# RWKV stage of a hybrid decoder layer: key norm by logarithm and exponential on full tiles, with reordered gate pieces, state copies and reloads

### What does this kernel compute?

```python
def rwkv7_mix(s, prev, S0, p):
    xs = s + (s_prev - s) * p['rw_mu']
    r, k, v, wd, ad = jnp.split(xs, SHIFT_SPLITS, axis=-1)
    w = -jax.nn.softplus(-(p['rw_w0'] + jnp.tanh(wd) @ p['rw_w2']).astype(F32)) - 0.5
    decay = jnp.exp(-jnp.exp(w))
    a = jax.nn.sigmoid((p['rw_a0'] + ad @ p['rw_a2']).astype(F32))
    kk = kf * p['rw_kk'].reshape(RW_HEADS, RW_HD)
    kk = kk * lax.rsqrt(jnp.sum(kk * kk, axis=-1, keepdims=True) + 1e-12)   # the key norm, per head of 64
    kf = kf * (1.0 + (a_h - 1.0) * p['rw_ka'].reshape(RW_HEADS, RW_HD))

    def step(S, inp):
        sa = jnp.einsum('bhij,bhj->bhi', S, kk_t)
        S = (S * w_t[:, :, None, :] - sa[..., None] * b_t[:, :, None, :]
             + v_t[..., None] * k_t[:, :, None, :])
        return S, jnp.einsum('bhij,bhj->bhi', S, r_t)

    S_T, o = lax.scan(step, ...)
    o = ((o - mean) * lax.rsqrt(var + GN_EPS)) * p['rw_gn_g'] + p['rw_gn_b']  # the output norm, per head
    return o + bonus, S_T

# around it: merged = g_a*(o_a @ w_oa) + g_b*(o_b @ w_ob) + g_c*(o_c @ w_oc);  y = x + merged @ w_out
```

### What was edited?

- The sums of squares are taken with the full block matrix of ones, so they come out already spread over all 64 rows of a head, 128x512; `1/sqrt(s)` becomes `exp(-0.5*ln(s))` on ScalarE over all columns. The narrow sums, the reciprocal of 8 columns and the spreading product `norm_rows` go. The output norm (128x256) is done the same way and its reciprocal on VectorE goes.
- A one-element logarithm is issued ahead of the wait for the sums.
- TensorE: the first two slots of pieces stand ahead of the first inverse product; the second chained product and the first turned block stand between the right and the left inverse products. ScalarE and VectorE follow that order.
- ScalarE copies the states ahead of the exponentials.
- SyncE reloads `X` ahead of `Xt`, and issues the load of `w_out` one step later.

```diff
--- before.py
+++ after.py
@@ -2298,7 +2298,7 @@
         wa_in = p.sem("wa_in")
         lvl = p.sb("lvl", [P, len(COARSE), 2, C], mybir.dt.uint8)
         prm = p.sb("prm", [P, 14, 4])
-        tiny = p.sb("tiny", [P, 2])
+        tiny = p.sb("tiny", [P, 3])
         lora, raw = ahead.lora, ahead.raw
         dd = early.take(0, 3, W)
         kf, kk, rkk = dd[:, 0], dd[:, 1], dd[:, 2]
@@ -2307,7 +2307,6 @@
         ec = p.sb("ec", [P, NCH, C + 1])
         ec_at = ec[:, :, 1:].rearrange("p (b c) t -> p b c t", c=2)
         ec_before = ec[:, :, 0:C].rearrange("p (b c) t -> p b c t", c=2)
-        nr = p.sb("nr", [P, 2 * NBK])
         AR = p.sb("AR", [P, 2, NBK + NBK // 2, P])
         Bn, Kt, vT = (p.sb(n, [P, 2, W]) for n in ("Bn", "Kt", "vT"))
         bon = p.sb("bon", [P, 2, OWN])
@@ -2357,12 +2356,12 @@
         F = lambda n, k=1: Track(p.sem(n), k)
         prep, par_pe, lvl_set, fine_set, halved = (p.sem(n) for n in ("prep", "par_pe", "lvl_set", "fine_set", "halved"))
         raw_in, bg_in = [F("raw0", 128), F("raw1", 128)], F("bg_in", 16)
-        NDI, NDO = 11, 7
+        NDI, NDO = 10, 6
         dvf, dvt = F("dvf", NDI), F("dvt", NDO)
         lo_pe, t_r, dd_r = F("lope"), F("tr", 2), F("ddr")
         mixed, sq_r, cum_r, rkk_r, kk_r, r1_out, exp_r = F("mix"), F("sqr"), F("cum"), F("rkr"), F("kkr"), F("r1o"), F("exr", 2)
-        sx_pe, sdx_r, rq_r, nb_pe, bon_pe, bon_r = F("sxpe"), F("sdx"), F("rq"), F("nbpe"), F("bope"), F("bnr")
-        mean_pe, mean_r, gsq_r, sv_pe, sdv_r, nrm_r = (F(n) for n in ("mnpe", "mnr", "gsq", "svpe", "sdv", "nrm"))
+        sx_pe, root_x, bon_pe, bon_r = F("sxpe"), F("rtx", 2), F("bope"), F("bnr")
+        mean_pe, mean_r, gsq_r, sv_pe, root_o, nrm_r = F("mnpe"), F("mnr"), F("gsq"), F("svpe"), F("rto", 2), F("nrm")
         tm_pe, tm_cp, gr_pe, gr_m = F("tmpe", 5), F("tmcp", 5), F("grpe", 4), F("grm", 4)
         qi_pe, qi_r, wi_pe = F("qipe"), F("qir", 4), F("wipe")
         inv_pe = [F("ipe0", 6), F("ipe1", 6)]
@@ -2382,8 +2381,8 @@
         b_pe, b_v, m_v, y_pe, y_v, s_pe, s_v = (p.sem(n) for n in ("ebpe", "ebv", "emv", "eype", "eyv", "espe", "esv"))
         stored = [stored_out[f"tokens{u}"] for u in range(2)]
         b_bank, s_bank, y_bank = [M, Tb[0], *G, *SO, Y0, Tb[1]], Tb[0], [M, Y0, *SO]
-        flows = [*raw_in, mixed, lo_pe, bon_r, mean_r, dd_r, bg_in, dvf, dvt, t_r, sq_r, cum_r, rkk_r, kk_r, r1_out, exp_r, sx_pe, sdx_r, rq_r, nb_pe,
-                 bon_pe, mean_pe, gsq_r, sv_pe, sdv_r, nrm_r, tm_pe, tm_cp, gr_pe, gr_m, fine, qi_pe, qi_r, wi_pe,
+        flows = [*raw_in, mixed, lo_pe, bon_r, mean_r, dd_r, bg_in, dvf, dvt, t_r, sq_r, cum_r, rkk_r, kk_r, r1_out, exp_r, sx_pe, root_x,
+                 bon_pe, mean_pe, gsq_r, sv_pe, root_o, nrm_r, tm_pe, tm_cp, gr_pe, gr_m, fine, qi_pe, qi_r, wi_pe,
                  *inv_pe, *inv_v, inv_a, *gu_r, st_pe, st_r, o_cp, tg_r, gated]
         NPREP = 3
         LAST = T // W - 1
@@ -2578,7 +2577,7 @@
                 def inverses_in(n, pair, u, j, c):
                     for h in range(2):
                         sp.wait_ge(*inv_pe[h].before2(n))
-                    for dst, src, done, loaded in ((Xt, xt_d, xt_out, xt_spread), (X, x_d, x_out, x_spread)):
+                    for dst, src, done, loaded in ((X, x_d, x_out, x_spread), (Xt, xt_d, xt_out, xt_spread)):
                         sp.wait_ge(done, (n + 1) * 16)
                         for cc in range(2):
                             sp.dma_start(dst[HALF[cc], u].rearrange("p e b c -> p (e b) c"), matrices(src, cc)).then_inc(loaded, 16)
@@ -2612,6 +2611,7 @@
                         unit(w)
                     if s == 15:
                         branch_weights()
+                    if s == 16:
                         out_weights()
                     if s == LAST_PIECES + 1:
                         last_weights()
@@ -2789,18 +2789,7 @@
                         pe.wait_ge(*tm_cp.now(cur[0], 5))
                     pe.wait_ge(*sq_r.now(n))
                     apart(pe, idle_pe)
-                    for b in range(NBK):
-                        last = mm(Tb[0][:, 2 * b:2 * b + 2], sq[:, b * P:(b + 1) * P], bones[:, 0:P:HD], start=True, stop=True)
-                    last.then_inc(sx_pe.sem, 1)
-
-
-                def norm_rows(n, pair, u, j, c):
-                    pe.wait_ge(*rq_r.now(n))
-                    apart(pe, idle_pe)
-                    for b in range(NBK):
-                        for e in range(2):
-                            last = mm(Tb[0][HALF[e], b * P:(b + 1) * P], nr[:, 2 * b + e:2 * b + e + 1].broadcast_to([P, HD]), ident[:], start=True, stop=True)
-                    last.then_inc(nb_pe.sem, 1)
+                    mm(Tb[0][:], bones[:], sq[:], start=True, stop=True).then_inc(sx_pe.sem, 1)
 
 
                 def bonus_product(n, pair, u, j, c):
@@ -2975,7 +2964,7 @@
                         if bonus_of(n) is not None:
                             pe.wait_ge(*bon_r.now(bonus_of(n)))
                         if out_before:
-                            pe.wait_ge(*sdv_r.now(out_before[0]))
+                            pe.wait_ge(*root_o.now(out_before[0], 1))
                     if b >= 2:
                         pe.wait_ge(*tm_cp.now(n, b - 1))
                     turn(b, *cur)
@@ -3011,19 +3000,20 @@
                     chunk(0)
                     branch_ahead(s, 0)
                     spread(s, 0)
+                    merge(s, 0)
+                    merge(s, 1)
                     if ch:
                         right_products(FINE, s, *ch)
-                    merge(s, 0)
-                    merge(s, 1)
                     spread(s, 1)
+                    chunk(1)
+                    branch_ahead(s, 1)
+                    if cur:
+                        turned_block(0, cur)
                     if ch:
                         left_products(FINE, *ch)
-                    chunk(1)
-                    branch_ahead(s, 1)
+                    if cur:
+                        turned_block(1, cur)
                     spread(s, 2)
-                    if cur:
-                        turned_block(0, cur)
-                        turned_block(1, cur)
                     chunk(2)
                     branch_ahead(s, 2)
                     if ch:
@@ -3081,8 +3071,6 @@
                         value_products(0, NBK, prev, *ch)
                         query_products(prev, *ch)
                     merge(s, 5)
-                    if nxt:
-                        norm_rows(*nxt)
                     if ch:
                         state_products(*ch)
                     if nxt:
@@ -3105,7 +3093,7 @@
                 schedule(pe, step)
                 for i in range(sum(AHEAD.values()), 3 * KD):
                     if i == 3 * 7:
-                        pe.wait_ge(*sdv_r.now(3))
+                        pe.wait_ge(*root_o.now(3, 1))
                         pe.wait_ge(so_cp, 5)
                     b_products(i // 3, i % 3, i % 3 + 1)
                 pe.wait_ge(*gated.now(3))
@@ -3212,9 +3200,9 @@
                         f(sg[:] if t < 2 * KD else sgb[:, t - 2 * KD], M[:, 0:GTOK], ACT.Tanh, scale=0.5).then_inc(f_a, 1)
 
                 def step(s, late, out, prev, ch, cur, nxt):
+                    gates(s, FIRST)
                     if ch:
                         half_inverse(FINE, *ch)
-                    gates(s, FIRST)
                     if nxt:
                         unshifted(*nxt)
                     for b in range(2) if cur else ():
@@ -3240,17 +3228,23 @@
                         decay_out(*nxt)
                     if prev and final(prev[4]):
                         outputs(*prev)
+                    if out or nxt:
+                        f(tiny[:, 2:3], tiny[:, 0:1], ACT.Ln)
                     if out:
                         act.wait_ge(*sv_pe.now(out[0]))
+                        f(gsq[:], Tb[1][:, OWNS], ACT.Ln, bias=tiny[:, 1:2], scale=1.0 / HD).then_inc(root_o.sem, 1)
                     if nxt:
                         act.wait_ge(*sx_pe.now(nxt[0]))
-                    if out:
-                        f(gsq[:], Tb[1][:, OWNS], ACT.Sqrt, bias=tiny[:, 1:2], scale=1.0 / HD).then_inc(sdv_r.sem, 1)
-                    if nxt:
-                        f(nr[:], Tb[0][:, 0:2 * NBK], ACT.Sqrt, bias=tiny[:, 0:1]).then_inc(sdx_r.sem, 1)
-                        exps(*nxt)
+                        f(sq[:], Tb[0][:], ACT.Ln, bias=tiny[:, 0:1]).then_inc(root_x.sem, 1)
                     if prev and final(prev[4]):
                         states(*prev)
+                    if out:
+                        act.wait_ge(*root_o.now(out[0], 1))
+                        f(gsq[:], gsq[:], ACT.Exp, scale=-0.5).then_inc(root_o.sem, 1)
+                    if nxt:
+                        act.wait_ge(*root_x.now(nxt[0], 1))
+                        f(sq[:], sq[:], ACT.Exp, scale=-0.5).then_inc(root_x.sem, 1)
+                        exps(*nxt)
                 schedule(act, step)
 
```

(20 more changed lines are left out.)

### Where does the old version spend its time?

How to read it: one execution, slowest core, us unless ns; L and a number is a source line. 1 busy time by engine, 2 the same in 40 slices (tenths; PEclk the granted TensorE clock), 3 DMA queues, 4 the chain that set the end, 5 groups by cost and what they waited for, 6 DMA issues and landing times. The chain is left out here.

```text
span 1394.3 us, 29482 instructions; the slowest of 8 cores (1378.8 to 1394.3 us)
## 1 busy us (share of the span) xinstructions
PE 1244.0 (89%) x11917; PEld 889.5 (64%) x11917; DVE 702.0 (50%) x1431; ACT 537.3 (39%) x1091; POOL 378.5 (27%) x706
## 2 busy tenths in 40 slices
PE   4779999999899996996799996789999999999798
PEld 3545555777566775763366664567787787777673
DVE  4556454221433323966465566346566676655242
ACT  4424545101110103664345463355555555544110
POOL 3020000353734611210430000035354453533200
PEclk9989999999999997998699997899999999999999
DMA  8111001523333364332735030544443533432620
GB/s 236 60 31 34 20 15 50 148 75 113 87 99 106 121 147 154 98 106 62 176 120 119 5 113 1 170 108 109 114 120 66 125 85 69 104 85 48 214 68 32
DMA packets 213219, 132.91 MB, mean 95 GB/s; under 512 B 132490, under 2 KB 196529, under 8 KB 211963
## 3 DMA queue, kind: packets, MB, share of 16 engines
q1 hardware_dynamic: 210302, 125.58, 34.0%
q0 software_dynamic: 2640, 4.93, 1.1%
q10 hardware_dynamic: 144, 0.52, 0.1%
HBM read 99.67 MB, written 31.33 MB: 94 GB/s over the span
## 5 line engine op out<-in xcount | busy, mean ns | idle before, releaser
L457 PE MATMUL z_acc<-hT,z_wg 128*128 128x448 f32 (+1 forms) x464 | 160.7, 504 | 10.8 <-DVE z_xa L661 9.8
L457 PEld LDWEIGHTS z_acc<-hT,z_wg 128*128 128x128 f32 x464 | 89.7, 196 | 75.6 <-issue 68.3
L2735 PE MATMUL r_M<-h_own,mw 128*128 128x264 f32 x384 | 112.3, 430 | 5.0 <-issue 2.2
L2735 PEld LDWEIGHTS r_M<-h_own,mw 128*128 128x128 f32 x384 | 72.8, 204 | 21.4 <-issue 4.4
L2670 POOL TENSOR_TENSOR r_fine_p<-r_fine_xt,r_fine_g 64x14 f32<-64x14 f32 (+6 forms) x224 | 77.0, 344 | 17.6
L2672 POOL TENSOR_TENSOR r_fine_xt<-r_fine_xt,r_fine_p 64x14 f32<-64x14 f32 (+6 forms) x224 | 75.0, 335 | 17.6
L807 ACT ACTIVATE z_st<-z_acc 128x320 f32<-128x320 f32 (+4 forms) x36 | 15.0, 420 | 167.6 <-PE z_acc L616 88.3
L596 PE MATMUL z_acc<-hT,z_wg 128*128 128x264 f32 (+1 forms) x320 | 73.5, 388 | 2.8 <-DMA z_wg<-in_w_in 2.8
L1648 PE MATMUL a_S<-early 97*128 97x512 f32 (+1 forms) x128 | 70.9, 643 | 4.2 <-PEq L81 3.6
L2667 POOL TENSOR_TENSOR r_fine_xt<-r_fine_g,r_fine_id 64x256 f32<-64x256 f32 x16 | 14.0, 875 | 210.0 <-DMA r_fine_g<-fine_g_d 210.0
L596 PEld LDWEIGHTS z_acc<-hT,z_wg 128*128 128x128 f32 x320 | 60.5, 190 | 14.8 <-DMA z_wg<-in_w_in 4.1
(11 more groups left out here) (617 smaller groups left out, 2768.0 us busy)
## 6 DMA issues: line engine op xcount, KB each, us to landing
z_wg<-in_w_in SPq DMA_DIRECT2D x18, 1024.0 KB, 6.4
mw<-in_w_in SPq DMA_DIRECT2D x12, 1024.0 KB, 6.8
ra<-zT SPq DMA_DIRECT2D x32, 256.5 KB, 3.9
z_wg<-in_w_in SPq DMA_DIRECT2D x9, 512.0 KB, 4.9
v_d<-p_vb SPq DMA_DIRECT2D x16, 256.0 KB, 2.3
mg<-v_d SPq DMA_DIRECT2D x8, 512.0 KB, 8.6
fine_g_d<-r_GT SPq DMA_DIRECT2D x32, 128.0 KB, 2.9
r_Xt<-fine_xt_d SPq DMA_DIRECT2D x32, 128.0 KB, 3.4
```

What stands on the lines that cost most here:

```text
L457: last = nc.tensor.matmul(acc[c][:, 0:tn], wt[:, u, k], hT[:, k, t0:t0 + tn], start=(k == 0), stop=(k == KD - 1))
L2735: last = mm(M[:, 0:GTOK], weights[:, k], h[:, k], start=(k == 0), stop=(k == KD - 1))
```

### How fast was the old version?

| | |
|---|---|
| time, median of 3 runs | 1408.2 us (1394.69 to 1424.29) |
| profiled execution, its own time | 1396.31 us |
| span of that profile (slowest core) | 1394.3 us; cores 1378.8 to 1394.3 |
| busy share: PE, DVE, ACT, POOL | 89%, 50%, 39%, 27% |
| granted TensorE clock, mean of a core | 0.952 to 0.962 |

### What happened to the run time?

The edit cost 0.62% of the run time.

| | before | after |
|---|---|---|
| time, median of 12 runs each | 1396.83 us | 1403.42 us |
| ratio of the undisturbed runs, 95% interval | 1 | 1.0062 [1.0037, 1.0088] |
| span of the profile, slowest core | 1394.3 us | 1399.5 us |
| span of core 3 | 1394.3 us | 1397.6 us |
| busy PE, DVE, ACT of the slowest core | 1244.0, 702.0, 537.3 us | 1231.0, 694.7, 555.8 us |

The change made the kernel slower by 0.6%. TensorE shows 13 us less busy time and the end still comes later. Every ratio in this text compares undisturbed runs with undisturbed runs of the kernel before taken beside them, so it is not the quotient of two medians printed here.

A forecast was written before the change was run, and what follows sets the result against it. TensorE was taken to bound the RWKV stage. The terms 23 + 8 + 5 - 6 = 30 us took the profile from 1394 to about 1364 us, and the median to about 1373 us, range 1354 to 1394.

The forecast's parts named there:

- the wait for VectorE: TensorE waits at the second chained product for VectorE's five full-tile operations: about 0.4 us a step, 6 us lost in all.
- The gains: Time returned in the RWKV stage: 23 us from the spreading product, 8 from the X reloads, 5 from the later w_out load.
- The norm: On TensorE, the spreading product (18.4 us) and its wait for the reciprocal (5.2 us) go, sums no cheaper: 23 us saved.
- The waits for X: TensorE's waits for the reload of X, about 12 us together; X landing about 1.3 us earlier returns 8 us.
- The issue held for 7.11 us behind the load of w_out: Issue of the packed inverse, in the step loading w_out; moving that load later returns about 5 us.
- The step from the profile to the median: About 1364 us in the profile was taken as about 1373 us median, as before's runs lie above its profile.
- ScalarE's chain as the bound: ScalarE to VectorE chain bounds every step by 2 us and more; 16 steps give back 35 us: 1412 us; slower, chance 0.05.

### Why was the prediction wrong?

**The outcome and its main cause.** 1373 us was forecast, with a range of 1354 to 1394; measured were 1403.42 us, 0.6% slower than before [1.0037, 1.0088]. The main cause is the new place of the second chained state product on TensorE. It was moved, with the first turned block, ahead of the left inverse products. The state that it reads is made by VectorE behind five or more full-tile operations, so TensorE waited 25.0 us in 14 places (2.6 us before the change), with the left inverse products, which were free to run but for some 0.7 us a step, stuck behind. With the old order of work and all else of the change kept, these waits were 3.6 us and the kernel took 1377.85 us, 0.9801 of before [0.9719, 0.9882]. With only that product and the turned block put back it took 1381.85 us, 0.9849 of before [0.9774, 0.9924].

**The step that failed: the wait for VectorE, put at 0.4 us a step and 6 us in all.** It was the right mechanism, named with the right place, and four times too small: 25.0 us. Eight waits were 0.5 to 1.4 us and six were 2.0 to 3.6 us, 16.6 of the 25.0 us. In these six VectorE has more between the full tiles and the state: in four of them, where the last block of a pair of heads is prepared, the query rows and the bonus product (0.42 us each), in the two of 2.99 and 3.21 us the three operations that gate a finished output (0.42 us each). And four of the six had a stretch at the lower clock at their end (granted 0.57 to 0.72). The forecast gave no row for its 0.4 us and carried it to all sixteen steps alike.

**What it did not see is that the shorter norm and the new order meet in one place.** The spreading product stood between the query products, which release VectorE's long queue, and the second chained product. Taking it out brings TensorE to the chained product over 1 us earlier and VectorE no sooner. Moving the left products behind the chained product takes away another 2.1 us of cover. Alone the order costs little: on the kernel before it took 1.0038 of before [0.9996, 1.0080], with 10.8 us of waits for the state. All of the change but the order gains 2.0%. Together they lose 0.6%, as they pass what VectorE needs. In the step looked at most closely the distance from the first to the second chained product was 5.78 us in the changed kernel and 5.78 us with the old order: VectorE set it, and what mattered was whether the left products were inside.

**The gains, forecast at 36 us before that subtraction.** All but the order gives 2.0%, about 28 us, so they fell 8 us short. The order took more than it all back, from 0.9801 to 1.0062 of before, some 36 us, where the forecast subtracted 6 us. That is more than the waits alone: of the 24.4 us by which 14 steps on core 3 were longer with it, 18.5 us were idle time of TensorE and 5.9 us longer busy time for the same products. The gains in parts:

- The norm was put at 23 us, or 1.4 us a step. In a step with almost no waits the kernel with the norm alone was 1.05 us shorter. That fits the rows: the spreading product's 18.4 us are 1.15 us a step, the sums cost 17.4 us for 16.2 us, and the wait for the reciprocal, counted as 5.2 us over all steps, lay in seven places.
- The norm alone did not keep that: TensorE came to X sooner and waited 21.6 us for it instead of 11.9 us, and from the stage's first lora product to the end the cores took 502.0 us in the mean for 507.6 us. With the reloads and the load of w_out moved too it was 483.5 us. The forecast added these gains as if each stood alone.
- The waits for X were 11.9 us; 0.3 us are left after the change, 5.7 us with the old order; 8 us were forecast.
- The issue held for 7.11 us behind the load of w_out takes 0.66 us now. The 5 us put on it are shown by nothing: the wait for X behind it was 2.86 us, and that is one of the seven that make the 11.9 us, so 8 and 5 us count a part twice. With the issue still held for 6.63 us (the norm alone) that wait was 0.90 us.

**The step from the profile to the median.** The forecast put the median 9 us above the profile. The kernel before had a median of 1396.83 us over twelve runs, for a span of 1394.3 us. So 1373 us stood for a smaller gain than the 30 us of its sum, and by the gain the miss is larger than by the time.

**The rival that the prediction named, ScalarE's chain as the bound, has a part, and not the main one.** With the logarithms and all table loads of the stage left out (the norms are then not computed) 19.3 of the 25.0 us of waits stayed and the time was 1396.03 us, 0.9952 of before [0.9911, 0.9992]. The stage took 501.2 us in the mean of the eight cores for 513.1 us in the changed kernel, 12 us less, where the old order made it 30 us less. These 12 us are the most that the longer chain can have cost by this, since the kernel before had table loads there as well (35, and 36 after). The forecast had put slower by this way at 1412 us; its 35 us on top of 1373 us would make 1408 us.

**The tables.** The trace shows two loads of 1.28 us in each step, one ahead of the early logarithm and one between logarithm and exponential. The Trainium skill ("ScalarE: Activation LUTs", section "Table sets: the hidden batching unit") says that a logarithm followed by an exponential needs one load, as one set holds both. The trace differs, and it decides here: 1.28 us of load stood between them in every step, so the exponential did not run from the set that the logarithm had loaded.

### What carries over to other kernels?

When work is taken out of an engine's stream, find what it had been covering: the engine then comes earlier to the next thing that depends on a slower neighbour. Before moving an instruction ahead of independent work in an engine's stream, take the release time of its last input from the trace, in the longest kind of step and not in a typical one; if the neighbour comes to it late, the independent work belongs in front. A part that gains alone (0.980) and a reordering that costs next to nothing alone (1.004) can end as a loss together (1.006), so time them apart and together.

### What was not expected of the hardware?

The gap between logarithm and exponential is a table load (1.28 us) though both functions stood next to each other. And a wait of 2.40 us on TensorE was followed by 4 us at a granted clock of 0.57, so that a group of products of 1.15 us took 1.95 us: the wait cost more than its own length. Stretches of 5 to 8 us around three other waits (2.99, 3.21 and 3.60 us) had 0.66, 0.72 and 0.60. But at 1063 us a wait of the same 2.40 us was followed by a granted clock of 1.00, so this loss does not follow every such wait.
